# Two-layer hybrid encoder on 8 cores: constants loaded from another queue, weight casts from the second step on

### What does this kernel compute?

```python
h = rmsnorm(x, norm_mix_pre[l])
p = h @ w_in[l]                                   # 1024 x 2080
fp, qp, kp, vp, gp, af, ab = jnp.split(p, IN_OFFSETS, axis=-1)
y_f = fourier_mix(fp)
y_g = gla_bidirectional(h, qp, kp, vp, gp, af, ab, ...)
m = jnp.concatenate([y_f, y_g], axis=-1) @ w_out[l]
x = x + rmsnorm(m, norm_mix_post[l])
h2 = rmsnorm(x, norm_ffn_pre[l])
f = (jax.nn.silu(h2 @ w_ffn_gate[l]) * (h2 @ w_ffn_up[l])) @ w_ffn_down[l]   # width 2816
x = x + rmsnorm(f, norm_ffn_post[l])
```

### Which lines change?

The nine loads of constants (identity, signs, norm weights) move from the head of SyncE's program to the head of ScalarE's. On SyncE x of step 0 and block 1 of w_in now go first, with `mz` behind block 1 and `tri` and `mask` behind block 0, in both layers. GpSimd issues no cast in step 0: by `GU_CAST` steps 1 to 5 issue two each, steps 6 and 7 three each.

```diff
--- before.py
+++ after.py
@@ -26,6 +26,8 @@
 WORDER = [1, 0, 2, 3, 4]
 WBLK = [(0, 512), (512, 1024), (1024, 1536), (1536, 2048), (2048, 2080)]
 NP = NF // 2
+
+GU_CAST = [[(i // 2, i % 2) for i in range(16) if t == min(1 + i // 2, 7 - (15 - i) // 3)] for t in range(9)]
 
 
 
@@ -782,6 +784,13 @@
                 if dr == 1:
                     square_o(l, ch)
 
+        e.dma_start(out=identb, in_=c_ident).then_inc(*s_const(0))
+        e.dma_start(out=sgn, in_=c_sgn).then_inc(*s_const("sgn"))
+        e.dma_start(out=alt, in_=c_alt).then_inc(*s_const("alt"))
+        for l in range(DEPTH):
+            e.dma_start(out=nwv[:, l, 0, :], in_=norm_mix_pre[l].rearrange("(c p) -> p c", p=128), allow_slow_non_contiguous=True).then_inc(*s_const(2 + 3 * l))
+            e.dma_start(out=nwv[:, l, 1, :], in_=norm_ffn_pre[l].rearrange("(c p) -> p c", p=128), allow_slow_non_contiguous=True).then_inc(*s_const(3 + 3 * l))
+            e.dma_start(out=wonorm[:, l:l + 1], in_=gla_on[l].rearrange("(p o) -> p o", o=1), allow_slow_non_contiguous=True).then_inc(*s_const(4 + 3 * l))
         w.wait_ge(s_ss0)
         w.wait_ge(s_const, 7)
         for l in range(DEPTH):
@@ -1306,9 +1315,9 @@
             load_walpha(l, 0)
             zero_q(l, 0)
             for t in range(9):
-                if t < 8:
-                    for n, src in enumerate((w_gate, w_up)):
-                        e.dma_start(out=gu_d[:, :, n, t, :].rearrange("f p n -> p f n"), in_=src[l, t * 128:(t + 1) * 128, :].rearrange("p (f n) -> p f n", f=NP)).then_inc(*s_gc(l, t, n))
+
+                for c, n in GU_CAST[t]:
+                    e.dma_start(out=gu_d[:, :, n, c, :].rearrange("f p n -> p f n"), in_=(w_gate, w_up)[n][l, c * 128:(c + 1) * 128, :].rearrange("p (f n) -> p f n", f=NP)).then_inc(*s_gc(l, c, n))
                 if t + 1 < 8:
                     for j in range(4):
                         power_a(t + 1, j)
@@ -1402,20 +1411,8 @@
 
     def sp_prog(e):
         w = Waits(e)
-        e.dma_start(out=identb, in_=c_ident).then_inc(*s_const(0))
-        e.dma_start(out=sgn, in_=c_sgn).then_inc(*s_const("sgn"))
-        e.dma_start(out=alt, in_=c_alt).then_inc(*s_const("alt"))
-        for l in range(DEPTH):
-            e.dma_start(out=nwv[:, l, 0, :], in_=norm_mix_pre[l].rearrange("(c p) -> p c", p=128), allow_slow_non_contiguous=True).then_inc(*s_const(2 + 3 * l))
-            e.dma_start(out=nwv[:, l, 1, :], in_=norm_ffn_pre[l].rearrange("(c p) -> p c", p=128), allow_slow_non_contiguous=True).then_inc(*s_const(3 + 3 * l))
-            e.dma_start(out=wonorm[:, l:l + 1], in_=gla_on[l].rearrange("(p o) -> p o", o=1), allow_slow_non_contiguous=True).then_inc(*s_const(4 + 3 * l))
         for l in range(DEPTH):
             x_src, x_fin = x_of(l)
-
-            e.dma_start(out=mz, in_=c_mz).then_inc(*s_mz(l))
-
-            e.dma_start(out=tri, in_=c_tri[0]).then_inc(*s_cG(l, 0, 0))
-            e.dma_start(out=mask, in_=c_mask[0]).then_inc(*s_cG(l, 0, 1))
 
             def load_x(t):
                 for j in range(4):
@@ -1433,7 +1430,10 @@
 
             load_x(0)
             load_w(1)
+            e.dma_start(out=mz, in_=c_mz).then_inc(*s_mz(l))
             load_w(0)
+            e.dma_start(out=tri, in_=c_tri[0]).then_inc(*s_cG(l, 0, 0))
+            e.dma_start(out=mask, in_=c_mask[0]).then_inc(*s_cG(l, 0, 1))
             for t in range(8):
                 if t + 1 < 8:
                     load_x(t + 1)
```

### What did one profiled run look like?

The page is one execution under the profiler, slowest core; times in us unless marked ns, Lnnn a source line. Parts: engine busy times, 40 slices in busy tenths (PEclk is TensorE's granted clock), DMA queues, the critical chain, the costliest instruction groups (busy, mean ns, idle before and its releaser), DMA issues.

```text
span 3249.2 us, 46708 instructions; the slowest of 8 cores (3225.5 to 3249.2 us)
## 1 busy us (share of the span) xinstructions
PE 2942.5 (91%) x15964; PEld 1404.5 (43%) x15964; DVE 1481.7 (46%) x2578; ACT 1099.8 (34%) x2024; POOL 432.9 (13%) x678
## 2 busy tenths in 40 slices
PE   3899866999999999999838998769999999999997
PEld 1344423444444444444313444334444444444443
DVE  2356744454444544443223567544544445444431
ACT  3565433233232332322135654332232322323221
POOL 1233112010100101000012331120101001010000
PEclk9999988999999999999968998879999999999999
DMA  7677467643534435343165662675424334243331
GB/s 158 167 144 145 81 169 178 200 136 111 169 103 164 135 112 169 103 144 110 52 171 154 146 156 69 183 179 187 145 100 171 128 139 143 103 169 124 124 111 52
DMA packets 180245, 447.19 MB, mean 138 GB/s; under 512 B 22256, under 2 KB 98608, under 8 KB 156464
## 3 DMA queue, kind: packets, MB, share of 16 engines
q1 hardware_dynamic: 94544, 294.74, 27.2%
q0 software_dynamic: 85472, 149.48, 19.4%
HBM read 406.97 MB, written 99.09 MB: 156 GB/s over the span
## 4 chain that ended last, share of the span: by engine, by line
PE 82%; DMA 5%; DVE 3%; ACT 3%; issue 2%; SPq 2%; POOL 1%; POOLq 1%; ACTq 0%; DVEq 0%
PE psum L678 19%; PE psum L660 19%; PE psum L685 19%; PE psum L418 8%; PE psum L635 6%; DMA arena<-w_in 2%; DMA arena<-x 1%; SPq L1467 1%; PE psum L415 1%; PE psum L515 1%; DMA arena<-c_dft 1%; PE psum L405 1%; PE psum L648 1%; PE psum L517 1%; PE psum L488 1%
## 5 line engine op out<-in xcount | busy, mean ns | idle before, releaser
L678 PE MATMUL psum<-arena 128*128 128x512 bf16 x2816 | 668.7, 380 | 3.6 <-DVE arena L1206 3.6
L685 PE MATMUL psum<-arena 128*128 128x512 bf16 x2816 | 666.2, 379 | 0.0
L660 PE MATMUL psum<-arena 128*128 128x512 bf16 x2816 | 617.0, 379 | 2.2 <-DVE arena L1231 2.2
L1231 DVE TENSOR_TENSOR arena<-psum,arena 128x512 bf16<-128x512 f32 x352 | 243.4, 692 | 739.8 <-PE psum L685 733.9
L903 ACT ACTIVATE arena<-psum 128x512 bf16<-128x512 f32 x352 | 210.4, 598 | 981.5 <-PE psum L678 981.3
L685 PEld LDWEIGHTS psum<-arena 128*128 128x128 bf16 x2816 | 275.9, 98 | 333.6 <-issue 2.4
L660 PEld LDWEIGHTS psum<-arena 128*128 128x128 bf16 x2816 | 273.2, 98 | 328.1 <-issue 5.7
L678 PEld LDWEIGHTS psum<-arena 128*128 128x128 bf16 x2816 | 269.5, 98 | 297.1 <-issue 7.5
L418 PE MATMUL psum<-arena 128*128 128x512 bf16 x1536 | 362.0, 384 | 32.1 <-DVE arena L1079 30.2
L944 DVE SCALAR_TENSOR_TENSOR arena<-psum,arena 128x1024 f32<-128x1024 f32 x128 | 164.2, 1283 | 320.8 <-ACT arena L732 288.1
L728 ACT ACTIVATE arena<-psum 128x1024 bf16<-128x1024 f32 x128 | 130.8, 1022 | 347.3 <-PE psum L660 238.1
(11 more groups left out here) (145 smaller groups left out, 2838.1 us busy)
## 6 DMA issues: line engine op xcount, KB each, us to landing
arena<-gu_d SPq DMA_DIRECT2D x176, 1024.0 KB, 5.9
arena<-x SPq DMA_DIRECT2D x32, 512.0 KB, 11.5
arena<-w_in SPq DMA_DIRECT2D x64, 256.0 KB, 7.5
arena<-x POOLq DMA_DIRECT2D x32, 512.0 KB, 14.1
xb_d<-arena POOLq DMA_DIRECT2D x32, 512.0 KB, 3.0
arena<-xb_d SPq DMA_DIRECT2D x32, 512.0 KB, 8.3
arena<-xb_d POOLq DMA_DIRECT2D x32, 512.0 KB, 11.9
y<-arena POOLq DMA_DIRECT2D x32, 512.0 KB, 3.0
```

The costliest lines, as they stand in the source:

```text
L660: i = e.matmul(bank[b0 + hf], lhsT=uTv[:, f, j * 128:(j + 1) * 128], rhs=wdv[:, f, hf * 512:(hf + 1) * 512], start=f == 0, stop=f == NF - 1)
L678: i = e.matmul(pg, lhsT=wv[:, 0, c, fs], rhs=e_hTv[:, c, :], start=c == 0, stop=c == 7)
L685: i = e.matmul(pu, lhsT=wv[:, 1, c, fs], rhs=e_hTv[:, c, :], start=c == 0, stop=c == 7)
L1231: e.tensor_tensor(out=uTv[:, f, :], in0=bank[1 + (f % 2) * 2], in1=r_sg[f % 2], op=ALU.mult).then_inc(*s_u(l, n))
```

### What were the times without the change?

| what | value |
|---|---|
| time before, median of 3 (lowest) | 3248.3 us (3244.24) |
| the profiled execution: time, span of its slowest core | 3251.07 us, 3249.2 us |
| spans of the 8 cores | 3225.5 to 3249.2 us |
| TensorE busy, share of the span | 91% |
| DMA queues: share of 16 engines (SyncE's, GpSimd's) | 27.2%, 19.4% |
| first two casts of layer 0 (issued at 27.7 and 28.8 us): issue to landing | 19.5 and 28.1 us |
| all 32 casts: issue to landing, least, median, most | 8.3, 17.1, 28.1 us |
| DMA share in the last steps of stage A, 340 to 380 and 380 to 400 us | 0.54 and 0.14 |
| the last of the loads of constants lands, VectorE goes on | 10.29 us |

### What happened to the run time?

Faster: a run takes 0.57% less time than it did.

The changed kernel took 3230.1 us (median of four executions) against 3248.2 us for the kernel before (median of four): ratio 0.9943, interval 0.9926 to 0.9960, so 0.57%, about 18.5 us (0.0057 x 3248), faster. The forecast was 35 us. The profiled execution has a slowest core of 3227.8 us; the span of the mean core fell from 3238.2 to 3220.2 us.

What follows compares the result with a forecast made beforehand. Each layer's start was taken as bound by transfers, not TensorE. Terms 14 + 14 + 6 + 1.5, less 1, gave about 35 us off 3248.3: 3213 us predicted, between 3199 and 3232.

Steps and rivals of the forecast that it cites:

- three issues go behind x in layer 1: Start of layer 1: three issues placed behind x were to save 1 to 2 us, entered as 1.5.
- late casts: Steps 6 and 7: a third cast in each, DMA engines about half busy, charged 0 to 2 us, entered as 1.
- The main cause: Step 0 of each layer: casts leave, two w_in waits shrink from 21.9 us to about 8, about 14 us per layer.
- The wait for x behind the weights: Start of layer 0: ScalarE's wait for the second group of x, 6.74 us, was to stay near 6 to 7.
- the early x: Layer 0: x issued at about 1 us, not 9.26; constants land shortly after 10, so 5 to 7 us count.
- The path to a slower time: Four staging buffers set w_in's pace, nothing won; late casts hold the stage's end some 10 us per layer: about 3268 us.

### Why the gain was half of the forecast

The forecast added up these terms: the two casts that GpSimd issued in step 0 of each layer leave the stretch in which w_in is waited for, 14 us in each layer; x is issued 8 us sooner in layer 0, worth 6 us; three issues go behind x in layer 1, 1.5 us; less 1 us for late casts. About 35 us in all; 18.5 us were measured (ratio 0.9943).

**The main cause was named rightly.** The gain is the two casts leaving step 0. With the new schedule of the casts alone, and every load where it was, the kernel took 0.9942 of the time before (0.9912 to 0.9972); with the new places of the loads alone, 1.0024 (1.0003 to 1.0045). The casts had filled the DMA engines just when each piece of w_in was waited for: between 40 and 60 us they took 43.4% of the engines' time on core 2, and the engines' busy share there, as the mean of eight cores, was 1.03 before and 1.06 with the loads alone moved, but 0.79 in the changed kernel and 0.64 with the casts alone moved. On core 5 two waits for w_in of 7.83 and 10.71 us became 3.90 and 4.40 us with the casts alone, and on the mean core the waits for w_in between 24 us and the second group of x fell from 20.6 to 4.8 us, more than the 14 of the forecast. The whole stretch from ScalarE's start to the fold, the first matmuls on the loaded weights, shrank by less, 12.7 us in layer 0 and 11.8 in layer 1. The wait for x behind the weights was not longer (7.8 us before, 7.1 after, on the mean core); but 2.8 us of ScalarE's copies of the turned x, and 1.4 us more of issuing w_in, came into the chain where the long waits had covered them.

**The term that failed is the early x.** For the loads that now go first in layer 0 the forecast took 5 to 7 us of the 8.2 us by which x is asked for sooner, since the constants landed shortly after 10 us. That moment was read from a kernel in which x was issued only 1 to 2 us before the last of the constants landed. Issued side by side with 2 MB of x and 1 MB of w_in the last of them landed at about 18 us on the mean core: on core 5 one issue of `gla_out_norm` took 7.88 us, where the longer of the two took 0.92 us before on the same core. ScalarE waits for all of them, so its step 0 began at 18.1 us on the mean core, 2.3 us later than before (15.8). When SyncE issued nothing until the constants were in, the same load was issued in 0.97 us from the same queue, and ScalarE began at 14.2 us. The constants are in many small packets, as the DMA view of the changed kernel shows for the first 20 us, core 0 (queue, kind: packets, MB, share of 16 engines):

```profile
...
q1 hardware_dynamic: 1152, 3.15, 49.2%
q10 hardware_dynamic: 4880, 0.05, 13.9%
...
```

The 0.05 MB on ScalarE's queue, q10, are four times as many packets as the 3.15 MB on SyncE's, q1. That their number is what makes them slow in this company is argued, not shown: no run changed it. The Trainium skill, in "DMA: Bandwidth & Descriptors", section "Issuing engines are not separate DMA queues", says that DMAs of all issuing engines "ultimately run on the same 16 DMA engines and interleave with each other", and that a second issuer saves only the issuing time; the trace agrees with the first, and here even the issuing time grew, from 0.92 to 7.88 us. The Trainium skill, in "DMA: Bandwidth & Descriptors", section "Rules for kernel authors", says that a strided last dimension becomes one descriptor for each element; the 4880 packets for 0.05 MB agree, four of the nine loads having 1024 strided elements each.

**The head start of x and the weights came to nothing.** After they had landed the DMA engines stood idle from 18 to 30 us on core 5, since only four staging buffers take w_in, and these are emptied only behind the constants and the norms of step 0. With the loads moved, the stretch to the fold was also some 2.7 us longer in layer 0 (50.5 against 47.8 us with the casts in step 0; 37.9 against 35.1 without them). What makes it longer there stays open: `mz`, 512 KB that now stand among the pieces of w_in, is one candidate, but with `mz` back ahead of x in the changed kernel the stretch was 36.2 us and began 2.3 us later, so the fold came no sooner (at 56.6 us, not 56.1). So in layer 0 the moved loads cost about 5 us (fold at 56.1 us on the mean core, and at 50.8 with the casts alone; 68.3 and 63.6 with the casts in step 0) where the forecast had a gain of 6: these 11 us are most of the 16.5 that are missing. Another 3.5 are the stretches that the casts left (24.5 us for 28). In layer 1 the moved `mz`, `tri` and `mask` brought 3.2 us ahead of ScalarE's first square and cost 2.5 behind it, about 0.7 net for the 1.5 forecast; there, with `mz` back ahead of x, 2.1 of the 2.5 us were gone.

**The late casts** were rightly held to be cheap within stage A: from the end of the fold to the column sums of the Fourier stage, some 351 us, the mean core took 0.8 us more than before in layer 0 and 0.2 less in layer 1. From there to the first gate matmul of layer 0 it took 2.2 us more (209.4, not 207.2), in layer 1 0.6 less; what these 2.2 us are stays open, and single cores lay between 202 and 212 us there before.

**The path to a slower time** in the forecast was that the ring of four staging buffers sets the pace of w_in, so that nothing is won. It was wrong that nothing is won, but the ring is the next limit: with eight buffers and nothing else different from the changed kernel the time was 0.9890 of before, about 17 us under the changed kernel's 0.9943, and the stretch to the fold fell from 37.9 and 36.2 to 30.0 and 29.2 us. So the forecast's sum, in which the transfers alone set the pace of w_in, did not hold once the casts had gone; eight buffers with the casts still in step 0 were not run.

### What carries over to other kernels?

A traffic that nobody waits for, such as a cast from memory to memory, is best kept out of the stretch in which the DMA engines are full and something else is waited for; read the busy share of that stretch, not of the whole span (there, the two queues were 27.2% and 19.4%). A second queue for small loads gave them no lane of their own here: where engines wait for them, try letting them land before the big ones are issued (here step 0 began 3.9 us sooner for it). And the landing time of a load, read from a trace, holds only for the company that it had there; loads that come sooner gain nothing when the ring behind them is full.

### What did the runs show of the hardware that was not expected?

The issue of one small load with 4-byte pieces, 0.5 KB in all, grew from 0.92 to 7.88 us (core 5), and from 0.99 to 6.77 us (core 0), when another queue had about 3 MB in flight, and to 8.10 us (core 5) with twice the pieces of w_in in flight, so the queue that issues it is itself held up. The two loads of 1024 single elements ahead of it on that queue were issued in 1.12 and 1.59 us (core 5); whether it waits for their packets the rows don't say. Holding back x and w_in until the constants were in, with x issued 8.4 us later, let step 0 begin 4.1 us sooner on core 5.

The two casts from memory to memory took far more of the DMA engines than their bytes suggest: between 40 and 60 us on core 2 they had 43.4% of the engines' time for 1.01 MB, where the loads of x and w_in beside them had 63.8% for 3.04 MB.
